# Two Fourier mixers: where the transformed token tiles are copied, and in which order the position products go

## The edit

Both engines' copies of tiles 0 to 7 now follow norm pieces 9, 11, ... 23, one behind each; tiles 8 and 9 are copied after the norm. The middle-column products of the first two ranges start when eight tiles are copied, ahead of the channel products of tiles 8 and 9; the first cosine product stands behind these, and the middle columns of the third range behind that. Each group has three cosine products, then three sine products; the cosine copy `cos_s` becomes one buffer over all tokens. The last norm statistics stand behind the products of tiles 0 and 1. The fetch of the linear map's weights waits for the last of the sine matrices.

```diff
@@ -148,8 +148,8 @@
         dA_s = place("dftA_s", o, 8 * 2 * 1024, BF16, "p (l c k) -> p l c k", l=8, c=2)
         o += 8 * 2 * 1024 * 2
         mid_s = place("mid_s", o, T, BF16)
-        cos_s = [place("cos_s%d" % q, o + T * 2 + q * 2048, 512, F32) for q in range(2)]
-        assert o + T * 2 + 2 * 2048 <= PR0 + 32 * T * 2
+        cos_s = place("cos_s", o + T * 2, T, F32)
+        assert o + T * 2 + T * 4 <= PR0 + 32 * T * 2
         o = norm_at + 5 * T * 2
         dB_s = place("dftB_s", o, 2 * 2 * 256, BF16, "p (l c k) -> p l c k", l=2, c=2)
         csd_s = place("csd_s", o + 2 * 2 * 256 * 2, 2 * 512, BF16, "p (l c) -> p l c", l=2)
@@ -264,6 +264,10 @@
         def step_of(d, y):
 
             return y if d == 0 else 10 * (y // 10) + 9 - y % 10
+
+        def token_tile(p):
+
+            return {9: 0, 11: 1, 13: 2, 15: 3, 17: 4, 19: 5, 21: 6, 23: 7}.get(p)
 
         def token_part(k):
 
@@ -456,6 +460,7 @@
                 if i % 2 == 0:
                     ssd(i)
                 else:
+                    pool.wait_ge(S["ld_dft3"], at("ld_dft3", i, 1, 3))
                     for pc in range(4):
                         fetch(fno_w[j, pc])
                 for pc in range(16):
@@ -602,15 +607,14 @@
 
             def fnet(i):
                 j = i // 2
-                u = 0
                 for l in range(2):
                     pe.wait_ge(S["ld_dft%d" % (2 + l)], at("ld_dft%d" % (2 + l), i, "csd"))
-                norm_stats(nmix(i), 2)
-                for t in range(10):
+
+                def channels(t):
                     for pair in range(2):
                         if t in (0, 4, 8):
                             pe.wait_ge(S["hT"], at("hT", nmix(i), 8 * (t // 4) + 4 * pair + 3))
-                        if u >= 2:
+                        if t:
                             pe.wait_ge(S["Yv" if pair else "Ya"], at("Yv" if pair else "Ya", i, t - 1))
                         for half in range(2):
                             gc = 2 * pair + half
@@ -620,8 +624,7 @@
                                          hT[:, 2 * gc + kt, t * 128:(t + 1) * 128],
                                          csd_s[:, kt, :].rearrange("p (b c) -> p b c", b=2)[:, :, k0:k0 + 128],
                                          half == 0 and kt == 0, kt == 1)
-                        ins.then_inc(S["cdft"], tick("cdft", i, u))
-                        u += 1
+                        ins.then_inc(S["cdft"], tick("cdft", i, t, pair))
 
                 def positions(a, lhsT, c, r, rows=128):
 
@@ -631,24 +634,46 @@
                                  lt in (0, 8), lt in (7, 9))
                     return ins
 
+                def middle_columns(r):
+                    return positions(1, lambda lt: Yt[:, lt, 128:993:9], 0, r, 97)
+
+                def cosines(gc, r):
+                    if gc:
+                        pe.wait_ge(S["cosa"], at("cosa", i, gc - 1, r))
+                    positions(0, lambda lt: Y[:, lt, gc, 0:128], 0, r).then_inc(S["cosft"], tick("cosft", i, gc, r))
+
+                def sines(gc, r):
+                    if gc:
+                        pe.wait_ge(S["fTv"], at("fTv", i, gc - 1, r))
+                    positions(1, lambda lt: Y[:, lt, gc, 128:256], 1, r).then_inc(S["ldft"], tick("ldft", i, gc, r))
+
+                channels(0)
+                channels(1)
+                norm_stats(nmix(i), 2)
+                for t in range(2, 8):
+                    channels(t)
+                pe.wait_ge(S["Ya"], at("Ya", i, 7))
+                pe.wait_ge(S["Yv"], at("Yv", i, 7))
+                for m in range(4):
+                    pe.wait_ge(S["ld_dft%d" % m], at("ld_dft%d" % m, i, 0, m))
+                middle_columns(0)
+                middle_columns(1)
+                channels(8)
+                channels(9)
+                cosines(0, 0)
                 pe.wait_ge(S["Ya"], at("Ya", i, 9))
                 pe.wait_ge(S["Yv"], at("Yv", i, 9))
-                for m in range(4):
-                    pe.wait_ge(S["ld_dft%d" % m], at("ld_dft%d" % m, i, 0, m))
-                for r in range(3):
-                    ins = positions(1, lambda lt: Yt[:, lt, 128:993:9], 0, r, 97)
-                ins.then_inc(S["mid"], tick("mid", i))
+                middle_columns(2).then_inc(S["mid"], tick("mid", i))
                 for gc in range(4):
+                    for r in range(1 if gc == 0 else 0, 3):
+                        cosines(gc, r)
+                    if gc == 0:
+                        pe.wait_ge(S["mida"], at("mida", i))
+                        pe.wait_ge(S["midz"], at("midz", i))
+                        for m in range(4):
+                            pe.wait_ge(S["ld_dft%d" % m], at("ld_dft%d" % m, i, 1, m))
                     for r in range(3):
-                        if gc:
-                            pe.wait_ge(S["fTv"], at("fTv", i, gc - 1, r))
-                        positions(0, lambda lt: Y[:, lt, gc, 0:128], 0, r).then_inc(S["cosft"], tick("cosft", i, gc, r))
-                        if gc == 0 and r == 0:
-                            pe.wait_ge(S["mida"], at("mida", i))
-                            pe.wait_ge(S["midz"], at("midz", i))
-                            for m in range(4):
-                                pe.wait_ge(S["ld_dft%d" % m], at("ld_dft%d" % m, i, 1, m))
-                        positions(1, lambda lt: Y[:, lt, gc, 128:256], 1, r).then_inc(S["ldft"], tick("ldft", i, gc, r))
+                        sines(gc, r)
                 for pc in range(4):
                     n, wv = weights(8, 256)
                     for oo in range(2):
@@ -997,14 +1022,12 @@
                 act.activation(out=rstd[:, cols], in_=rstd[:, cols], func=AF.Exp, scale=-0.5).then_inc(
                     S["rstd"], tick("rstd", q, r))
 
-            def normed(q, mb, b_off, squares, inverses, ahead_of_last=None):
+            def normed(q, mb, b_off, squares, inverses, behind=None):
 
                 if q:
                     square_last(q, 0)
                 inverse(q, 0)
                 for p in range(24):
-                    if p == 16 and ahead_of_last is not None:
-                        ahead_of_last()
                     for r in range(1, 3):
                         if q and p == squares[r - 1]:
                             square_last(q, r)
@@ -1014,6 +1037,8 @@
                     act.wait_ge(S["tf"], at("tf", q, p))
                     act.activation(out=hT[:, k, cols], in_=tmod[p % 4][:, 0:width], func=AF.Identity,
                                    bias=mb[:, b_off + k, u:u + 1]).then_inc(S["hT"], tick("hT", q, p))
+                    if behind is not None:
+                        behind(p)
 
             def mlp(i):
                 mb = mods[i % 2]
@@ -1034,14 +1059,14 @@
                 j = i // 2
                 q = nmix(i)
 
-                def keep(first, last):
-                    for t in range(first, last):
-                        act.wait_ge(S["cdft"], at("cdft", i, 2 * t))
-                        copy(Y[:, t, 0:2, :], PM[0][:, 0:512].rearrange("p (g c) -> p g c", g=2)).then_inc(
-                            S["Ya"], tick("Ya", i, t))
-
-                normed(q, mods[i % 2], 0, (5, 10), (7, 13), lambda: keep(0, 4))
-                keep(4, 10)
+                def keep(t):
+                    act.wait_ge(S["cdft"], at("cdft", i, t, 0))
+                    copy(Y[:, t, 0:2, :], PM[0][:, 0:512].rearrange("p (g c) -> p g c", g=2)).then_inc(
+                        S["Ya"], tick("Ya", i, t))
+
+                normed(q, mods[i % 2], 0, (5, 10), (7, 13), lambda p: keep(token_tile(p)) if token_tile(p) is not None else None)
+                keep(8)
+                keep(9)
                 act.wait_ge(S["mid"], at("mid", i))
                 copy(mid_s[0:97], PA[1][0:97, 0:T]).then_inc(S["mida"], tick("mida", i))
                 act.wait_ge(S["mida"], at("mida", i))
@@ -1052,16 +1077,17 @@
                     act.wait_ge(S["fTv"], at("fTv", i, gc, r))
                     copy(fT[row, 2 * gc + 1, cols], mid_s[row, cols]).then_inc(S["fTa"], tick("fTa", i, gc, r))
 
-                for n in range(12):
-                    gc, r = n // 3, n % 3
-                    cols, _, width = part_of(r)
-                    act.wait_ge(S["cosft"], at("cosft", i, gc, r))
-                    if n >= 2:
-                        act.wait_ge(S["fTv"], at("fTv", i, (n - 2) // 3, (n - 2) % 3))
-                    copy(cos_s[n % 2][:, 0:width], PA[0][:, cols]).then_inc(S["cosa"], tick("cosa", i, n))
-                    if n:
-                        middle(n - 1)
-                middle(11)
+                for gc in range(4):
+                    for r in range(3):
+                        cols, _, _ = part_of(r)
+                        act.wait_ge(S["cosft"], at("cosft", i, gc, r))
+                        if gc:
+                            act.wait_ge(S["fTv"], at("fTv", i, gc - 1, r))
```

(29 more changed lines are left out.)

## What the kernel has to compute

```python
def fourier_mixer(h, w_out, b_out):
    b, L, D = h.shape
    hg = h.astype(jnp.float32).reshape(b, L, N_FGROUPS, D // N_FGROUPS)
    f = jnp.fft.fft2(hg, axes=(1, 3), norm="ortho").real
    return f.reshape(b, L, D).astype(h.dtype) @ w_out + b_out
...
for i in range(DEPTH):
    hp = rmsnorm(xp, norm_mix_w[i]) * (1.0 + cm_p) + sm_p
    hs = rmsnorm(xs, norm_mix_w[i]) * (1.0 + cm_s) + sm_s
    ...
        op = fourier_mixer(hp, fno_w_out[j], fno_b_out[j])
        os_ = fourier_mixer(hs, fno_w_out[j], fno_b_out[j])
    xp = xp + gm_p * op
    ...
    xp = xp + gf_p * sq_relu_mlp(hp, mlp_w1[i], mlp_w2[i])
```

## The kernel as it stood

| | before |
|---|---|
| time, median of 3 runs | 2519.75 us (2519.44 to 2520.02) |
| the profiled execution: time of its slowest core | 2519.3 us |
| its span, on that core (others 2509.3 to 2516.4) | 2519.3 us |
| TensorE products busy | 2339.4 us, 93% of the span |
| VectorE, ScalarE busy | 46%, 41% |
| share of the chain of waits that ended last: TensorE | 82% |
| ScalarE, VectorE, issue, DMA in that chain | 5%, 5%, 4%, 3% |
| VectorE copies of token tiles (L1438) | 20, 682 to 693 ns each |

### Its profile

One profiled execution on the slowest core, in us unless ns is written; L12 is line 12 of the kernel. 1 busy time (PEld: TensorE's weight loads), 2 busy tenths in 40 slices (PEclk: granted clock), 3 DMA queues, 4 the chain that ended last, 5 costly groups with the idle time before them and its releaser, 6 DMA issues.

```text
span 2519.3 us, 44759 instructions; the slowest of 8 cores (2509.3 to 2519.3 us)
## 1 busy us (share of the span) xinstructions
PE 2339.4 (93%) x16862; PEld 1296.1 (51%) x16862; DVE 1153.7 (46%) x1549; ACT 1029.2 (41%) x1417; POOL 381.8 (15%) x470
## 2 busy tenths in 40 slices
PE   2999899998999979999999989999999998989998
PEld 1555455544555544555555545555455554545554
DVE  0766388755331145431148726875533114453213
ACT  2766477624220045321046746774232104452101
POOL 1010455200111000111000025540011100000000
PEclk9999999999999989999999998999999998999999
DMA  9383322123666422567642313221356654123333
GB/s 200 71 144 64 80 81 77 60 59 67 117 116 116 80 84 34 101 118 128 134 84 51 58 43 93 86 81 47 59 103 122 116 95 109 18 46 64 59 60 100
DMA packets 71087, 215.87 MB, mean 86 GB/s; under 512 B 7776, under 2 KB 10208, under 8 KB 70880
## 3 DMA queue, kind: packets, MB, share of 16 engines
q0 software_dynamic: 42912, 151.28, 34.6%
q1 hardware_dynamic: 27968, 61.74, 7.1%
HBM read 332.78 MB, written 31.46 MB: 145 GB/s over the span
## 4 chain that ended last, share of the span: by engine, by line
PE 82%; ACT 5%; DVE 5%; issue 4%; DMA 3%; ACTq 0%; DVEq 0%; SPq 0%; POOL 0%; POOLq 0%
PE pa L476 78%; PE pm L476 5%; DMA arena<-xT 2%; DVE arena L1307 2%; DVE arena L1310 2%; ACT arena L1015 1%; ACT arena L1258 1%; DMA arena<-ssd_w_zx 1%; ACT arena L975 1%; ACT arena L1243 0%; ACT arena L994 0%; DVE pm L1310 0%; ACT arena L1161 0%; DVE arena L1438 0%; ACT arena L989 0%
## 5 line engine op out<-in xcount | busy, mean ns | idle before, releaser
L476 PE MATMUL pa<-arena 128*128 128x512 bf16 (+5 forms) x14550 | 2238.5, 314 | 97.5 <-ACT arena L1102 26.3
L476 PEld LDWEIGHTS pa<-arena 128*128 128x128 bf16 (+2 forms) x14550 | 1187.4, 100 | 1065.0 <-issue 252.0
L1310 DVE TENSOR_TENSOR arena<-arena 128x1024 bf16<-128x1024 bf16 (+5 forms) x448 | 401.2, 908 | 440.8 <-ACT arena L1029 369.3
L1307 DVE SCALAR_TENSOR_TENSOR arena<-pa,arena 128x1279 f32<-128x1279 f32 (+3 forms) x164 | 203.5, 1255 | 466.2 <-PE pa L476 435.4
L1029 ACT ACTIVATE arena<-pa 128x1280 f32<-128x1280 f32 x128 | 158.0, 1237 | 392.8 <-PE pa L476 392.8
L982 ACT ACTIVATE arena<-arena 128x1280 bf16<-128x1280 f32 x56 | 71.0, 1268 | 564.2 <-DVE arena L1307 474.5
L476 PE MATMUL pm<-arena 128*128 128x2 bf16 (+4 forms) x2312 | 205.4, 210 | 73.2 <-ACT arena L975 22.3
L403 POOL TENSOR_TENSOR arena<-arena 128x512 bf16<-128x512 bf16 x160 | 208.8, 1308 | 307.6 <-PE pm L476 284.9
L1243 ACT ACTIVATE arena<-pa 128x512 bf16<-128x512 f32 x320 | 189.6, 599 | 123.5 <-PE pa L476 118.8
L1310 DVE TENSOR_TENSOR arena<-pa,arena 128x512 bf16<-128x512 f32 (+4 forms) x308 | 185.6, 614 | 107.2 <-PE pa L476 76.7
L1307 DVE SCALAR_TENSOR_TENSOR arena<-arena 128x512 f32<-128x512 f32 (+4 forms) x294 | 185.9, 689 | 76.4 <-ACT arena L1071 29.6
(11 more groups left out here) (44 smaller groups left out, 319.7 us busy)
## 6 DMA issues: line engine op xcount, KB each, us to landing
arena<-mlp_w POOLq DMA_DIRECT2D x128, 512.0 KB, 6.9
arena<-ada_w POOLq DMA_DIRECT2D x96, 512.0 KB, 5.1
st_out<-arena SPq DMA_DIRECT2D x80, 256.0 KB, 2.1
arena<-ssd_w_zx POOLq DMA_DIRECT2D x32, 512.0 KB, 6.0
arena<-xT SPq DMA_DIRECT2D x16, 640.0 KB, 12.4
arena<-ssd_w_out POOLq DMA_DIRECT2D x16, 512.0 KB, 9.4
arena<-dftA SPq DMA_DIRECT2D x16, 512.0 KB, 7.7
x_spill<-arena SPq DMA_DIRECT2D x8, 640.0 KB, 8.0
```

The lines of the kernel that those rows point to most:

```text
L476: return pe.matmul(out, lhsT, rhs, start=start, stop=stop, skip_group_check=True)
L1307: return dve.scalar_tensor_tensor(out=out, in0=in0, scalar=scalar, in1=in1, op0=op0, op1=op1)
L1310: return dve.tensor_tensor(out=out, in0=in0, in1=in1, op=op)
```

## A guess before measuring

No engine is full; a chain of norm pieces and copies, in lockstep with TensorE through one buffer per engine, bounds the stage. Starting 9.6 us earlier less about 2 leaves 8 a layer, 16 in all: 2519.75 - 16, about 2503.5 us (2497 to 2511).

## Measured

About level: a run takes 0.35% less time than it did.

The changed kernel takes 2511.85 us, the median of 5 runs (2510.64 to 2513.08), beside 2520.02 us for the kernel before. The ratio is 0.9965 (95% interval 0.9954 to 0.9976), so 8.8 us were gained (8.2 between the two medians) where 16 were forecast, and the time lies just above the forecast range. Times are medians of all executions; ratios, and means over several executions, leave out those with one half of the chip at a lower granted clock.

The account below looks back on a forecast made before the run.

Parts of the forecast that it names:

- The start of the position products: In each Fourier layer, the first position product was to come at 914 instead of 923.6 us, 9.6 us earlier.
- the extra 0.3 us: Added for each of the eight copies, because each still waits for a product that the previous copy released.
- The sum: ScalarE's load from 896.45 us: pieces 5.6 and 3.3, copies 4.8, last square and inverse 1.3; 15 us, so 911.5.
- Tiles 8 and 9 among the position products: These tiles, with one round trip, fall among the position products and take back about 2 us a layer.
- The cosine products that fill the wait for the middle column: Among the position products, cosines ahead of sines fill the short wait for the middle column; no size given.
- The strongest way to no gain: Thinner products keep TensorE's granted clock at half for 16 us more, costing 8 us a layer, leaving about 2519 us.
- The gain reaches the end: Behind the stage TensorE works without gaps, so the gain of 16 us was expected to reach the kernel's end.

## Review

### Why the prediction was wrong

The direction was right, and so was the source of the gain: copies of transformed tiles no longer hold up the norm pieces, and TensorE's position products start earlier. With these interleaved copies, but all ten tiles first and the old alternation of products, the products started 24.2 us instead of 28.4 us after the matrices began to load, and the kernel took 0.9976 of the time; the whole change took 0.9965. Wrong were the rhythm in which pieces and copies take turns, and with it the size: 16 us were forecast, 8.8 measured. A Fourier layer's stage, from the first load of the position matrices to the linear map's first ScalarE copy, fell from 67.4 us to 62.1, by 5.3 instead of 8. Of the 2.7 us that are missing, 1.4 are the start of the position products and 1.3 what came behind it.

- *The start of the position products, forecast 9.6 us earlier.* Measured 8.2 us. The step that failed is the extra 0.3 us that the sum adds for each copy because it waits for a product. The sum took ScalarE's own load as the rhythm, two narrow pieces (of 256 tokens) and a copy, 2 x 0.41 + 0.60 + 0.30 = 1.72 us a tile; the trace after has 2.29 in the four turns that have narrow pieces, 0.87 us over ScalarE's load instead of 0.30. VectorE's copy stands ahead of the two pieces that ScalarE needs next, and waits there for TensorE, so the turn is a ring of: products, VectorE's copy, VectorE's pieces, ScalarE's pieces, ScalarE's copy, products. ScalarE sat idle for 0.8 to 1.1 us in most of these turns. With only VectorE's copies moved two pieces later the turn took 1.43 us, the products started at 16.7 instead of 20.1 us, and the time fell to 2501.27 us, 0.9925 of that before. Of the difference between the turns, 0.86 us, 0.50 is the order and 0.36 came with TensorE's granted clock, which stood at 0.63 in the mean of these turns in the changed kernel and at 1.00 in that run: at 1.00 (2.4 GHz) a turn took 1.93 us in the changed order and 1.43 in the other, at 0.50 (1.2 GHz) 2.34 and 1.85. The four turns alone are 2.3 us longer than forecast; that the start missed by only 1.4 is in part luck, as the wide pieces and copies ahead of them, from 900.02 us to the copy of tile 3 at 908.34, took 8.3 us where the sum has 9.6.
- In the words of the Trainium skill, "ACT/DVE are strict FIFO" (TensorE: Matmul & The Clock Gate, section Architectural detail: the array is 16× 32×32, not 1× 128×128). The trace agrees: VectorE idled 1.03 us before its copy of tile 4 with the next two pieces behind it, and made them at once when the copy was done.
- *Tiles 8 and 9 among the position products, forecast to take back about 2 us.* This term was too small, too. Against the kernel with all ten tiles first, the positions took 42.0 instead of 38.3 us: 3.7 us given back of the 4.0 by which they started earlier. 16 products and a round trip are 926.24 - 923.82 = 2.4 us of that; most of the rest is TensorE's clock, for which the term had nothing. In 11 of 16 stages (8 cores, 2 layers) the first position products ran for a while at the lower of the two levels, 1.2 instead of 2.4 GHz: the first 16 took 5.20 us on core 7, first layer, at a mean granted clock of 0.69, against 3.75 us at 1.00 in the run with VectorE's copies later, and the positions took 42.4 us on that core against 40.9.
- *The cosine products that fill the wait for the middle column.* Right in sign, small against the kernel before: the positions took 38.3 us with the new order and all ten tiles, 38.7 in the kernel before run again. The new order is needed by the new cosine copies all the same: with all ten tiles first and alternating products the linear map waited 1.54 us at its start, and the kernel took 2514.82 us instead of 2512.31.
- *The strongest way to no gain, a granted clock that stays low.* It came in a smaller form: about 1.5 us among the position products of 11 of 16 stages, and about 0.4 us a tile in the four turns, not 8 us a layer.
- *The gain reaches the end.* Right: in the two profiled executions a core took 402.5 us from the first matrix load of the second Fourier layer to its end before the change and 397.2 after it (means of 8 cores), the same 5.3 us as the stage. Two stages make 10.6 us. Over several executions the mean core gained 9.6 us and the slowest 9.3, against executions of the kernel before that ran later; against those that ran beside the changed kernel the slowest core gained 8.2 to 8.8. No run shows where the remaining 1.0 to 2.4 us went.

So the copies between the pieces made the gain (a start 4.2 us earlier by themselves), the order of the products served the new cosine copies, and the start at eight tiles brought 0.3 us a layer. The place of VectorE's copies, with the lower clock that came with it, cut the gain by 3.4 us a layer at the start and about one more among the positions: 2511.85 us instead of 2501.27.

### What to carry to other kernels

When work of two engines is interleaved through one buffer, write down the ring that one turn makes, product, copy, piece, copy, and sum it over the engines; the load of one engine is only a lower bound. On an engine that works in order, put an instruction that waits for another engine behind the pieces that the other engine is waiting for: moving one engine's copies by two pieces was worth more here (about 10 us, with the higher clock that came with it) than the whole change (8.8 us). And before work is started early, look at what of it only changes places: starting the position products on eight of ten tiles brought the start 4.0 us forward and the stage 0.3 us.

### What the runs showed of the hardware

In the same stretch of the same core, TensorE's granted clock differed between two orders of the same work. On core 7, first Fourier layer, from about the copy of tile 3 to the position products, it was 0.66 in the changed kernel, and eight channel products took 1.86 us at the lower level; in the kernel with VectorE's copies later it was 1.00, and they took 1.03 us. Busy time does not tell the two stretches apart, 6.54 us of products in 10.4 us and 5.59 us in 9.2 us, since products last longer at the lower level: 33 of them ran in the first and 40 in the second. Whether the sparser products brought the lower clock or the lower clock made them sparser, no run separates. All 16 stages of the kernel with VectorE's copies later began their position products at the higher level and took 40.9 to 41.0 us for the positions; of the changed kernel's 16 stages 5 took 40.9 and 11 took 42.3 to 42.8 us.
